# Three expert stages: the first streamed transfer in two halves, gather and gate interleaved at the head, and a rounding moved from GpSimd to VectorE

## The chip, the cores and the metric

The kernel runs on one core of one Trainium2 chip. The metric is the device time of one launch in microseconds, median of three runs. A second number, the span, is the time from the first to the last instruction in one profiled execution.

## The reference, cut to what matters

Two layers of one model and one layer of a second are applied to 256 tokens of width 1024. Each layer ends in a mixture of 16 experts, and these three mixtures move nearly all the bytes. Everything is float32.

```python
# layers 0 and 1: softmax router, best group of 4 experts by its top 2, top 2 in it; d_expert = 1024
out[t] += gate[t, e] * (silu(x[t] @ w_gate[e]) * (x[t] @ w_up[e])) @ w_down[e]      # 16 experts, 2 per token
# last layer: a router for 4 groups and one for 4 experts in each; d_ff = 512
for g in range(4):
    hid = silu(t @ w_gate[g]) * (t @ w_up[g]) * combine[:, g]                       # 2 of 16 are not zero
    out = out + hid @ w_down[g]
```

Ahead of each mixture stand attention, projections, a norm and the router. An expert of the first two layers has 3 x 4 MB of weights, one of the last layer 3 x 2 MB.

## The kernel before

**Tokens are gathered by matmul.** The router gives each token a slot in its experts. `mark(g)` on VectorE writes a 0/1 matrix `pick` for a group of experts (2 in the first two stages, 4 in the last; 64 slots each). `gather(g, part, to)` on TensorE multiplies the token rows by `pick`, which leaves the chosen tokens, transposed, in a PSUM bank; `tokens(g, part, of)` on ScalarE copies the bank to SBUF and raises the semaphore `xe`. In the first two stages a group has two parts (8 matmuls of 128 columns each, for four of the eight 128-row chunks of the width). In the last stage it has four parts (8 matmuls of 256 columns each, for two chunks), and the tokens go in as two rounded halves, `x_hi` (ScalarE, L1554) and `x_lo = x - x_hi` (GpSimd, L2297), which replaces `x` in place.

**The weights are streamed in pieces of 2 MB** by SyncE's queue into 6 places of a ring and 3 or 4 further places in working memory. A piece is half of a matrix in the first two stages (4 chunks of 1024 columns) and a whole matrix in the last (8 chunks of 512 columns). The order is gate of expert 0; then for each expert e: up of e, gate of e+1, down of e. A piece can be loaded when the piece that lay in its place before has been used: TensorE raises `used` with the last matmul of each piece and `load` on SyncE waits for that count (L2329 to L2342). The places are full when a stage starts, and the first transfer that has to wait for a piece of the same stage waits for piece 0, the first of expert 0's gate.

**The head of a stage on TensorE**, before the loop over experts, is written out by hand. `up("gate", g_bank, 0, chunks)` is the gate product of expert 0 for some chunks; it raises `used` when it has passed the last chunk of a piece.

```python
# first two stages                            # last stage
gather(0, 0, m_bank)                          gather(0, 0, m_bank); gather(0, 1, y_bank); gather(0, 2, u_bank)
gather(0, 1, y_bank)                          wait xe >= 2
wait xe >= 1                                  up("gate", g_bank, 0, range(2))
up("gate", g_bank, 0, range(4))   # piece 0   gather(0, 3, m_bank)
gather_next(-1)                               up("gate", g_bank, 0, range(2, 4))
up("gate", g_bank, 0, range(4, 8))            wait xe >= 4; up("gate", g_bank, 0, range(4, 8))   # piece 0 ends
```

**The router of the last stage** is a chain: norm on VectorE (L1639), turning of the tokens on TensorE (L501) with copies by ScalarE (L1258) and VectorE (L2173), logits (L611), then `route_2` on VectorE (L1808 to L1834) with two exponentials on ScalarE (L1316, L1317) in it, the slot positions on TensorE (L616 to L620, raised after `chosen`, L1826), slots on VectorE (L1761), `mark(0)` (L1854), and the first gather (L706). `keep_going` (L606) issues matmuls whose result nobody reads. In the lists below, a float32 matmul can have two records, so its count is then twice that of the instructions.

Of the kernel before, what the change touches and what calls it, by code (L numbers as in the profile page):

```python
# [35 lines left out]
RAW = RING  # L36
# [91 lines left out]
def build(nc, a, out):  # L128
    from contextlib import ExitStack
    with ExitStack() as ctx:  # L130
# [170 lines left out]
        class Pass:  # L301
# [5 lines left out]
            def __init__(self, wg, wu, wd, width, n0, slots, before, more, joining=()):  # L307
# [13 lines left out]
                for i in range(self.pieces):  # L321
# [5 lines left out]
                    self.landed.append(16 * uses[place])  # L327
                self.uses = {m: self.place.count(m) for m in order}
# [7 lines left out]
                                pick=TC * E // self.group, pickg=2 * E, gathered=E, xe=E, pick_turned=E // 2 if pairs else E, pickT=E // 2 if pairs else E, scattered=4, shift=1, piece=16 * self.pieces // RAW, tail=16)  # L336
# [96 lines left out]
        def _(pe):  # L433
# [254 lines left out]
            def experts(ph, p, first, end, closing=False):  # L688
# [9 lines left out]
                def gather(g, part, to):  # L698
# [4 lines left out]
                    for c in range(n):  # L703
# [4 lines left out]
                    ins.then_inc(sem("gathered"), 1)  # L708

                def piece(matrix, e, q):  # L710
                    i = ph.at(matrix, e, q)
                    pe.wait_ge(*ph.there(i, B))
                    return ph.room(i)
# [7 lines left out]
                def up(matrix, to, e, chunks):  # L721
                    per = PIECE // ph.width
                    for c in chunks:
# [5 lines left out]
                        if b == per - 1:  # L729
                            ins.then_inc(sem("used"), 1)  # L730

# [82 lines left out]
                if first == 0 and ph.group == 4:  # L814
# [422 lines left out]
        def _(act):  # L1237
# [309 lines left out]
            for j in range(0, DC, 4):  # L1547
                empty(xT[:, j:j + 4, 0:P], "xT")
            took[0] += 1
            empty(xT[:, 4:8, P:2 * P], "xT")  # L1550
            took[0] += 2
            for c in range(TC):
                act.wait_ge(S("norm"), NORM_AT["ffn"] - TC + 1 + c)
                act.copy(x_hi[:, c, :], x[:, c, :]).then_inc(S("x_hi"), 1)  # L1554
# [12 lines left out]
        def _(dve):  # L1567
# [635 lines left out]
        def _(pool):  # L2203
# [91 lines left out]
            for c in range(TC):  # L2295
                pool.wait_ge(S("x_hi"), c + 1)
                pool.tensor_tensor(x_lo[:, c, :], x[:, c, :], x_hi[:, c, :].bitcast(F32), ALU.subtract).then_inc(S("x_lo"), 1)  # L2297
# [114 lines left out]
```

## Time and profile before

| | |
|---|---|
| device time, median of 3 runs | 1779.5 us (1777.12 to 1779.89) |
| the profiled execution | 1779.17 us, span 1777.4 us |
| granted TensorE clock, mean | 0.993 of full speed |
| busy share | PE 96%, VectorE 18%, ScalarE 16%, GpSimd 4% |
| first stage: first gather, end of the last expert | 135.7 us, 577.6 us |
| second stage | 714.6 us, 1158.1 us |
| last stage | 1551.5 us, 1769.2 us |

A matmul counts as busy while it waits behind another in the array, so the 96% doesn't say that TensorE is the bound. What to read instead is who waits for whom, and the bytes per second that the DMA engines move.

### The profile page before, as it was taken

To read this page: it belongs to the slowest core of one execution; us is meant where nothing else is said; L and a number is where in the kernel's file an instruction comes from. 1 tells how busy PE (TensorE), PEld (TensorE's weight loads), DVE (VectorE), ACT (ScalarE), POOL (GpSimd) and SP (SyncE) were. 2 spreads that over 40 slices of the span, in tenths; PEclk is the share of its full clock that TensorE was granted. 3 is DMA by queue.
4 is the path that set the end of the run, shared out by engine and by line. 5 is a ranking of instruction groups with operands and counts; after the bars stand their busy time and mean duration, and the time that the engine had idled before them with its cause. 6 is when DMAs were issued, how large, how long until landed. Compare 5 with 4: busy or idle time off the path is not lost.

```text
span 1777.4 us, 18894 instructions
## 1 busy us (share of the span) xinstructions
PE 1704.5 (96%) x8254; PEld 863.1 (49%) x8254; DVE 320.9 (18%) x754; ACT 284.8 (16%) x535; POOL 64.7 (4%) x92
## 2 busy tenths in 40 slices
PE   8999999989988999999998998999999999999997
PEld 7764443333433776444333343356654454565653
DVE  1340000000000335000000000031113132322222
ACT  2301110101010222111010101123140110122212
POOL 4000000000000101000000000050000000100000
PEclk9999999999999999999999999999999999899999
DMA  9878999999999927899999999994333425389996
GB/s 329 298 282 361 428 427 428 427 428 427 427 426 417 370 100 281 348 430 426 427 428 428 427 427 426 418 332 160 142 132 130 164 95 240 139 342 426 425 425 254
DMA packets 84499, 597.40 MB, mean 336 GB/s; under 512 B 5720, under 2 KB 14672, under 8 KB 51376
## 3 DMA queue, kind: packets, MB, share of 16 engines
q1 hardware_dynamic: 80848, 586.35, 80.9%
q0 software_dynamic: 3552, 9.65, 1.7%
q8 instruction: 72, 1.18, 0.3%
q14 instruction: 27, 0.22, 0.0%
HBM read 594.93 MB, written 1.05 MB: 335 GB/s over the span
## 4 chain that ended last, share of the span: by engine, by line
PE 65%; issue 18%; DMA 15%; DVE 1%; ACT 1%; POOL 0%; SPq 0%; DVEq 0%; POOLq 0%
PE psum L718 28%; PE psum L509 15%; DMA ring<-in_w_gate_dram 10%; PE psum L541 8%; DMA ring<-in_w_up_dram 4%; PE psum L706 3%; PE psum L751 2%; PE psum L548 2%; PE psum L571 1%; PE psum L667 1%; PE psum L584 1%; PE psum L599 1%; PE psum L501 1%; PE psum L772 1%; PE psum L611 0%
## 5 line engine op out<-in xcount | busy, mean ns | idle before, releaser
L718 PE MATMUL psum<-ring,xT 128*64 128x512 f32 (+1 forms) x2048 | 424.2, 562 | 34.4 <-DMA ring<-in_w_up_dram 17.1
L718 PEld LDWEIGHTS psum<-ring,xT 128*64 128x64 f32 x2048 | 146.9, 138 | 284.4 <-issue 252.6
L509 PE MATMUL psum<-ring,xT 128*128 128x512 f32 x592 | 258.5, 593 | 2.2 <-DVE work L2059 1.5
L718 PE MATMUL psum<-ring,work 128*64 128x512 f32 x1056 | 234.9, 593 | 2.4 <-ACT work L1361 1.4
L509 PEld LDWEIGHTS psum<-ring,xT 128*128 128x128 f32 x592 | 111.1, 190 | 136.9 <-issue 133.5
L1909 DVE TENSOR_TENSOR work<-work,psum 128x512 f32<-128x512 f32 (+1 forms) x48 | 43.5, 906 | 639.4 <-PE psum L718 639.4
L718 PEld LDWEIGHTS psum<-ring,work 128*64 128x64 f32 x1056 | 74.9, 137 | 147.2 <-issue 137.3
L541 PE MATMUL psum<-xT,ring 128*128 128x256 f32 x512 | 113.3, 380 | 1.5 <-DVE xT L1600 1.5
L1361 ACT COPY work<-psum 128x512 f32<-128x512 f32 (+1 forms) x48 | 24.7, 514 | 525.5 <-PE psum L772 525.5
L541 PEld LDWEIGHTS psum<-xT,ring 128*128 128x128 f32 x512 | 96.1, 190 | 15.0 <-DVE xT L1600 1.9
L1258 ACT ACTIVATE work<-psum 128x512 f32<-128x512 f32 (+1 forms) x88 | 50.8, 590 | 241.8 <-PE psum L509 122.9
L509 PE MATMUL psum<-ring,work 128*128 128x512 f32 x176 | 77.1, 594 | 1.3 <-DVE work L1600 0.7
L2257 POOL TENSOR_TENSOR rstd<-var,con 128x1 f32<-128x1 f32 (+1 forms) x19 | 17.0, 892 | 1669.9 <-DVE var L1614 1336.2
L718 PE MATMUL psum<-work,xT 128*64 128x512 f32 (+1 forms) x416 | 76.6, 513 | 0.0
L751 PE MATMUL psum<-work 64*128 64x512 f32 x256 | 63.6, 615 | 1.4 <-ACT work L1373 1.4
L706 PE MATMUL psum<-work,x 128*128 128x128 f32 x512 | 62.3, 275 | 0.0
L706 PEld LDWEIGHTS psum<-work,x 128*128 128x128 f32 x512 | 59.7, 192 | 1.7 <-issue 1.6
L509 PEld LDWEIGHTS psum<-ring,work 128*128 128x128 f32 x176 | 33.2, 190 | 42.1 <-issue 40.3
L1373 ACT COPY work<-psum 128x512 f32<-128x512 f32 x32 | 18.7, 585 | 204.2 <-PE psum L718 204.2
L1862 DVE TENSOR_SCALAR work<-con,slot_main,gates 128x128 f32<-128x128 f32 x64 | 19.3, 343 | 174.7 <-PE psum L779 174.7
L718 PEld LDWEIGHTS psum<-work,xT 128*64 128x64 f32 x416 | 29.0, 137 | 40.0 <-issue 33.7
L718 PE MATMUL psum<-ring,prm 128*64 128x256 f32 x384 | 45.6, 391 | 2.4 <-DMA ring<-in_w_exp_up_dram 2.4
(274 smaller groups left out, 1279.8 us busy)
## 6 DMA issues: line engine op xcount, KB each, us to landing
ring<-in_w_gate_dram SPq DMA_DIRECT2D x53, 2048.0 KB, 22.3
ring<-in_w_up_dram SPq DMA_DIRECT2D x53, 2048.0 KB, 24.6
ring<-in_w_down_dram SPq DMA_DIRECT2D x52, 2048.0 KB, 23.5
ring<-in_w_in_dram SPq DMA_DIRECT2D x16, 2048.0 KB, 9.4
ring<-in_w_exp_up_dram SPq DMA_DIRECT2D x16, 2048.0 KB, 21.1
ring<-in_w_exp_down_dram SPq DMA_DIRECT2D x11, 2048.0 KB, 22.8
work<-in_w_gate_dram SPq DMA_DIRECT2D x9, 2048.0 KB, 16.2
work<-in_w_exp_gate_dram SPq DMA_DIRECT2D x9, 2048.0 KB, 17.9
```

What stands on the lines that cost most here:

```text
L501: ins = pe.transpose(b[:, c * P:(c + 1) * P], tile_of(src, t)[:, (4 * j + c) * P:(4 * j + c + 1) * P], ident)
L509: ins = pe.matmul(b[:, cols_at[0]:cols_at[1]], lhsT=lhsT(c), rhs=rhs(c), start=(c == order[0]), stop=(c == order[-1]))
L541: ins = pe.matmul(b[:, cc * T:(cc + 1) * T], lhsT=w[:, c, f:f + P], rhs=act[:, c, :], start=(c == 0), stop=(c == k - 1))
L548: ins = pe.matmul(b[:, t * n:(t + 1) * n], lhsT=act[:, c, t * P:(t + 1) * P], rhs=w[:, c, :], start=(c == 0), stop=(c == k - 1))
L706: ins = pe.matmul(to[:, c * width:(c + 1) * width], lhsT=src[:, t, at:at + P], rhs=pick[:, t, :], start=(k == 0), stop=(k == len(terms) - 1))
L718: ins = pe.matmul(to[part * CAP:(part + 1) * CAP, 0:n], lhsT=lhsT, rhs=w[:, half * n:(half + 1) * n], start=first, stop=last)
L751: ins = pe.matmul(psum[2 * t + half], lhsT=pickT[rows_h, t, :], rhs=y[rows_h, :], start=(e == 0 and not ph.more and ph is not phases[-1]), ...
L1258: act.activation(dst, src, func, **kw).then_inc(S(product + "_a"), 1)
L1361: act.copy(hT[:, 0:F], y_bank[:, 0:F]).then_inc(sem("hT"), 1)
L1373: act.copy(y, y_bank).then_inc(sem("y"), 1)
L1862: dve.tensor_scalar(pickg[:, c, :], iota, ph.slots[:, c, e:e + 1], gates[:, c, e:e + 1], ALU.is_equal, ALU.mult).then_inc(sem("pickg"), 1)
L1909: dve.tensor_tensor(by_rows(h[:, 0:F], j), in_order(silu[:, 0:F], j), in_order(u_bank[:, 0:F], j), ALU.mult).then_inc(sem("h"), 1)
```

## The change

It has four parts. (1) The transfer that takes piece 0's place (its number is `split`) is made in two halves of 1 MB: the first when TensorE has used the first half of piece 0 (a new semaphore `half`), the second when it has used all of it. TensorE waits for both before it uses the piece. (2) In the head of the first two stages, `gather(0, 1)` is cut into two times 4 matmuls, with the gate product of chunks 0 and 1 between them. (3) In the head of the last stage, the gate product of chunks 0 and 1 moves ahead of `gather(0, 2)`, and that of chunks 2 and 3 ahead of `gather(0, 3)`. (4) `x_lo` is computed by VectorE, and ScalarE makes `x_hi` ahead of its last copy of turned tokens, not behind it.

```diff
+                self.split = self.last.index(0)
...
-                def gather(g, part, to):
+                def gather(g, part, to, first=0, end=None):
...
-                    for c in range(n):
+                    for c in range(first, end or n):
...
-                    ins.then_inc(sem("gathered"), 1)
+                    if end is None:
+                        ins.then_inc(sem("gathered"), 1)
...
+                    if i == ph.split and not ph.more:
+                        pe.wait_ge(sem("early"), B["early"] + 16)
...
+                        elif b == per // 2 - 1 and ph.at(matrix, e, q) == 0 and not ph.more:
+                            ins.then_inc(sem("half"), 1)
...
+                    pe.wait_ge(sem("xe"), plus(1, B["xe"]))
+                    up("gate", g_bank, 0, range(2))
                     gather(0, 2, u_bank)
                     pe.wait_ge(sem("xe"), plus(2, B["xe"]))
-                    up("gate", g_bank, 0, range(2))
+                    up("gate", g_bank, 0, range(2, 4))
                     gather(0, 3, m_bank)
-                    up("gate", g_bank, 0, range(2, 4))
                     pe.wait_ge(sem("xe"), plus(4, B["xe"]))
...
-                    gather(0, 1, y_bank)
+                    gather(0, 1, y_bank, 0, 2)
                     pe.wait_ge(sem("xe"), plus(1, B["xe"]))
-                    up("gate", g_bank, 0, halves[0])
+                    up("gate", g_bank, 0, range(2))
+                    gather(0, 1, y_bank, 2)
+                    up("gate", g_bank, 0, range(2, 4))
                     gather_next(-1)
...
+            def rounded_off(c):
+
+                dve.wait_ge(S("x_hi"), c + 1)
+                dve.tensor_tensor(x_lo[:, c, :], x[:, c, :], x_hi[:, c, :].bitcast(F32), ALU.subtract).then_inc(S("x_lo"), 1)
+
+            rounded_off(0)
+            turned_twice = lent[0] + 1
             b = borrow()
             dve.tensor_copy(xT[:, 0:4, P:2 * P], b.rearrange("p (a b) -> p a b", a=4)).then_inc(S("xT_v"), 1)
+            dve.wait_ge(S("a_full"), turned_twice)
+            rounded_off(1)
             count = route_2(3)
...
-            for c in range(TC):
-                pool.wait_ge(S("x_hi"), c + 1)
-                pool.tensor_tensor(x_lo[:, c, :], x[:, c, :], x_hi[:, c, :].bitcast(F32), ALU.subtract).then_inc(S("x_lo"), 1)
...
+                    if early:
+                        sp.dma_start(ph.room(i)[:, 0:2048], half(0)).then_inc(sem("early"), 16)
+                        sp.wait_ge(sem("used"), B["used"] + 1)
+                        sp.dma_start(ph.room(i)[:, 2048:], half(1)).then_inc(sem("piece%d" % ph.place[i]), 16)
```

TensorE at the head of the first stage, before. L548 is the end of a projection, L706 a gather, L718 a product of `up`:

```order
L548 MATMUL psum<-ring,work 128x256 x4
L706 MATMUL psum<-work,x 128x128 x16
L718 MATMUL psum<-ring,xT 64x512 x8
L706 MATMUL psum<-work,x 128x128 x8
L718 MATMUL psum<-ring,xT 64x512 x16
```

The same place in the changed kernel (a gather is now L707, a product L722):

```order
L549 MATMUL psum<-ring,work 128x256 x4
L707 MATMUL psum<-work,x 128x128 x12
L722 MATMUL psum<-ring,xT 64x512 x4
L707 MATMUL psum<-work,x 128x128 x4
L722 MATMUL psum<-ring,xT 64x512 x4
L707 MATMUL psum<-work,x 128x128 x8
L722 MATMUL psum<-ring,xT 64x512 x16
```

Four gather matmuls moved behind the first half of the gate product of piece 0. The instructions up to the end of piece 0 (16 gather, 8 gate) are the same, and so are those up to the end of the next piece.

SyncE's transfers at the head of the first stage, before. The last row ahead of the pair of gate pieces waits for the stage before; each of the pair waits for `used`:

```order
L2342 DMA prm<-in_w_up_dram 128x4096
L2342 DMA ring<-in_w_up_dram 128x4096
L2342 DMA ring<-in_w_gate_dram 128x4096 x2
L2342 DMA ring<-in_w_down_dram 128x4096
L2342 DMA work<-in_w_down_dram 128x4096
```

And in the changed kernel:

```order
L2368 DMA prm<-in_w_up_dram 128x4096
L2368 DMA ring<-in_w_up_dram 128x4096
L2363 DMA ring<-in_w_gate_dram 128x2048
L2365 DMA ring<-in_w_gate_dram 128x2048
L2368 DMA ring<-in_w_gate_dram 128x4096
L2368 DMA ring<-in_w_down_dram 128x4096
L2368 DMA work<-in_w_down_dram 128x4096
```

The first gate piece became two transfers; the second is one transfer as before, and stands behind both.

VectorE ahead of the last stage's router, before. L1639 is the norm, L2173 the copy of turned tokens, L1808 and on the router:

```order
L1639 SCALAR_TENSOR_TENSOR x<-work,rstd,prm 128x64x8 x2
L2173 COPY xT<-psum 128x4x128
L1808 TENSOR_TENSOR rt<-psum,br 128x2x20
L1812 TENSOR_REDUCE rsm<-rt 128x2
```

And in the changed kernel:

```order
L1648 SCALAR_TENSOR_TENSOR x<-work,rstd,prm 128x64x8 x2
L2185 TENSOR_TENSOR x_lo<-x,x_hi 128x1024
L2190 COPY xT<-psum 128x4x128
L2185 TENSOR_TENSOR x_lo<-x,x_hi 128x1024
L1817 TENSOR_TENSOR rt<-psum,br 128x2x20
L1821 TENSOR_REDUCE rsm<-rt 128x2
```

The two subtractions stand around the copy, ahead of the router's first instruction.

## Rows read from the trace of the kernel before

**Rows 1.** The page: bytes moved in 40 slices, and the gate transfers

```profile
GB/s 329 298 282 361 428 427 428 427 428 427 427 426 417 370 100 281 348 430 426 427 428 428 427 427 426 418 332 160 142 132 130 164 95 240 139 342 426 425 425 254
...
ring<-in_w_gate_dram SPq DMA_DIRECT2D x53, 2048.0 KB, 22.3
```

**Rows 2.** The chain that ended last: start us, us, what (x counts records)

```profile
135.74 3.57 PE psum L706 x32
...
142.89 1.98 PE psum L706 x16
...
531.28 25.57 DMA ring<-in_w_up_dram
```

**Rows 3.** Timeline of the DMA queue, first stage's head: two issues in one row

```profile
142.93 5.89 SPq L2342 DMA_DIRECT2D ring<-in_w_gate_dram  x2
```

**Rows 4.** Stretches of 1 us, first stage's head: busy time, PEclk, DMA share, GB/s

```profile
145.00:146.00 1.00, 1.00 (x6) 0.29 (x4) 0.00 (x0) 0.98 (x2) 0.00 (x0) 1.00 1.17 442
...
149.00:150.00 1.00, 1.00 (x6) 0.29 (x4) 0.00 (x0) 0.10 (x1) 0.00 (x0) 1.00 1.22 311
150.00:151.00 1.00, 1.00 (x8) 0.42 (x6) 0.00 (x0) 0.00 (x0) 0.00 (x0) 1.00 0.54 180
```

**Rows 5.** Timeline of ScalarE, first stage's head

```profile
137.56 0.58 ACT L1329 COPY xT<-psum 128x512 f32<-128x512 f32 x1 [1.20 <-PE psum L706]
```

**Rows 6.** Timeline ahead of the last stage: start us, us, engine, operation [idle before]

```profile
1540.30 4.66 POOL L2297 TENSOR_TENSOR x_lo<-x,x_hi 128x1024 fp32r<-128x1024 f32 x2 [5.41 <-ACT x_hi L1554]
...
1541.21 4.52 PE L606 MATMUL psum<-con 128*128 128x512 f32 x6
1541.40 0.20 DVE L1808 TENSOR_TENSOR rt<-psum,br 128x40 f32<-128x40 f32 x1 [2.46 <-PE psum L611]
...
1541.92 0.75 DVE L1816 TENSOR_SCALAR rsm<-rt,rsm 128x4 f32<-128x4 f32 x1
...
1542.67 2.31 DVE L1816 TENSOR_SCALAR rsm<-rt,rsm 128x4 f32<-128x4 f32 x1
...
1545.15 0.23 ACT L1316 ACTIVATE rt<-rt 128x32 f32<-128x32 f32 x1 [2.69 <-DVEq L1820]
...
1547.80 0.19 DVE L1826 TENSOR_TENSOR sel<-rt,rsm 128x32 f32<-128x32 f32 x1
...
1548.14 0.37 PE L616 MATMUL psum<-sel,con 128*128 128x16 f32 x2 [2.41 <-DVE sel L1826]
...
1550.15 0.19 DVE L1761 SCALAR_TENSOR_TENSOR rt<-psum,sel 128x32 f32<-128x32 f32 x1 [0.86 <-PE psum L620]
...
1551.50 0.65 PE L706 MATMUL psum<-pick,x_hi 128*128 128x256 f32 x1
```

**Rows 7.** Groups of VectorE by line and shape: count, busy us, mean ns

```profile
L2152 DVE TENSOR_TENSOR work<-work,prm 128x1024 f32<-128x1024 f32 x2 | 2.3, 1216 | 0.0
...
L1614 DVE TENSOR_SCALAR var<-mv 128x1 f32<-128x1 f32 x10 | 1.5, 154 | 0.3
```

**Rows 8.** Stretches of 2 us around the last stage's router

```profile
1542.00:1544.00 2.00, 2.00 (x3) 0.70 (x3) 2.00 (x3) 0.47 (x1) 2.00 (x2) 0.50 0.00 0
...
1550.00:1552.00 2.00, 2.00 (x5) 0.89 (x5) 1.74 (x9) 0.00 (x0) 0.00 (x0) 0.50 0.00 0
...
1554.00:1556.00 2.00, 2.00 (x14) 2.00 (x13) 0.00 (x0) 0.85 (x2) 0.00 (x0) 0.65 0.00 0
```

**Rows 9.** Timeline, last stage's head: gates of chunks 2 to 7, copy of part 3

```profile
1558.47 2.81 PE L718 MATMUL psum<-ring,xT 128*64 128x256 f32 x24
1558.58 0.58 ACT L1329 COPY xT<-psum 128x512 f32<-128x512 f32 x1 [1.57 <-PE psum L706]
```

**Rows 10.** Timeline of the DMA queue, last stage's head

```profile
1561.32 0.38 SPq L2342 DMA_DIRECT2D ring<-in_w_exp_down_dram  x1
1566.08 0.33 SPq L2342 DMA_DIRECT2D ring<-in_w_exp_up_dram  x1
1571.43 0.33 SPq L2342 DMA_DIRECT2D work<-in_w_exp_gate_dram  x1
```

**Rows 11.** Timeline of TensorE, end of the last stage

```profile
1742.05 7.09 PE L718 MATMUL psum<-ring,prm 128*64 128x256 f32 x48 [2.39 <-DMA ring<-in_w_exp_up_dram]
```

More of the change, by code:

```diff
@@ L335, in __init__ @@
                 self.per = dict(used=self.pieces, silu=E, h=E, t_full=E, hT=E, y=2 * E if pairs else E, y_lo=2 * E if pairs else 0, slot_gate=E // 2 if pairs else 0,
-                                pick=TC * E // self.group, pickg=2 * E, gathered=E, xe=E, pick_turned=E // 2 if pairs else E, pickT=E // 2 if pairs else E, scattered=4, shift=1, piece=16 * self.pieces // RAW, tail=16)
+                                pick=TC * E // self.group, pickg=2 * E, gathered=E, xe=E, pick_turned=E // 2 if pairs else E, pickT=E // 2 if pairs else E, scattered=4, shift=1, piece=16 * self.pieces // RAW, tail=16, half=1, early=16)
                 times = MORE if more else 1
@@ L1548, in _ @@
                 empty(xT[:, j:j + 4, 0:P], "xT")
+            for c in range(TC):
+                act.wait_ge(S("norm"), NORM_AT["ffn"] - TC + 1 + c)
+                act.copy(x_hi[:, c, :], x[:, c, :]).then_inc(S("x_hi"), 1)
             took[0] += 1
@@ L1551, in _ @@
             took[0] += 2
-            for c in range(TC):
-                act.wait_ge(S("norm"), NORM_AT["ffn"] - TC + 1 + c)
-                act.copy(x_hi[:, c, :], x[:, c, :]).then_inc(S("x_hi"), 1)
             routed(3)
@@ L2294, in _ @@
             root("ffn")
-            for c in range(TC):
-                pool.wait_ge(S("x_hi"), c + 1)
-                pool.tensor_tensor(x_lo[:, c, :], x[:, c, :], x_hi[:, c, :].bitcast(F32), ALU.subtract).then_inc(S("x_lo"), 1)
             root("final")
@@ L2326, in load @@
                     i = ph.at(matrix, e, q)
-                    if ph.last[i] >= 0:
+                    early = i == ph.split and not ph.more
+                    if early:
+                        sp.wait_ge(sem("half"), B["half"] + 1)
+                    elif ph.last[i] >= 0:
                         sp.wait_ge(sem("used"), plus(ph.last[i] + 1, B["used"]))
@@ L2339, in load, with half @@
                     src = src.rearrange("(b p j) n -> p b (j n)", p=P, j=j)
-                    if i < ph.pieces - 1 or ph.more:
+                    def half(k):
+                        return src[:, k] if src.shape[1] > 1 else src[:, 0, k * 2048:(k + 1) * 2048]
+                    if early:
+                        sp.dma_start(ph.room(i)[:, 0:2048], half(0)).then_inc(sem("early"), 16)
+                        sp.wait_ge(sem("used"), B["used"] + 1)
+                        sp.dma_start(ph.room(i)[:, 2048:], half(1)).then_inc(sem("piece%d" % ph.place[i]), 16)
+                    elif i < ph.pieces - 1 or ph.more:
                         dst = ph.room(i).rearrange("p (b n) -> p b n", b=src.shape[1])
@@ L2343, in load @@
                     else:
-                        for half, name in enumerate(("piece%d" % ph.place[i], "tail")):
-                            part = src[:, half] if src.shape[1] > 1 else src[:, 0, half * 2048:(half + 1) * 2048]
-                            sp.dma_start(ph.room(i)[:, half * 2048:(half + 1) * 2048], part).then_inc(sem(name), 16)
+                        for k, name in enumerate(("piece%d" % ph.place[i], "tail")):
+                            sp.dma_start(ph.room(i)[:, k * 2048:(k + 1) * 2048], half(k)).then_inc(sem(name), 16)
                 for q in range(ph.nq):
```

## The prediction

> **What bounds the kernel now.** I read the bytes in 40 slices first. Long stretches stand at 425 to 428 GB/s, in each of the three expert stages; between them it falls to 100 to 160 [rows 1]. So the mixtures are limited by the weight stream and what lies between them by something else. The chain of waits says the same: late in the first stage TensorE stands 25.57 us before a piece of up [rows 2]. A stage that is bound by its stream ends when the last piece lands, and that is set by the moment from which the stream no longer pauses. A transfer that starts earlier is worth something only if that moment moves.
>
> That moment has to be found at the head. In the first stage SyncE issues the transfer into piece 0's place at 142.93 us, and the next, which waits for piece 1, at 142.93 + 5.89 - 0.33 = 148.49 us, the row being two issues of 0.33 us [rows 3]. The first transfer reaches the full rate in the stretch that begins at 145.00, some 2.07 us after its issue. In the two stretches from 149 to 151 us the engines move 311 and 180 GB/s, against 427 [rows 1, 4]. That is (427 - 311 + 427 - 180) x 1 us = 0.36 MB, or 0.85 us of the stream, lost: the first transfer is done and the second, due at its full rate at 148.49 + 2.07 = 150.56 us, is not there yet. After that TensorE frees pieces faster than the stream fills them. So the stream of this stage is held by the **second** transfer, which waits for piece 1, and the first is early already.
>
> **The last stage's head.** VectorE's router chain holds everything there. Two instructions on 4 columns take 0.75 and 2.31 us, where such a one takes 0.154 us [rows 6, 7]. GpSimd's two subtractions run from 1540.30 to 1544.96 us. If they are equal, the first ends at 1542.63; the two slow instructions end at 1542.67 and 1544.98. VectorE is let go when GpSimd is done, twice [rows 6]. That is a block, not a lower speed. The Trainium skill, "SBUF — State Buffer", section "Who interferes with whom", has it as an exclusive lock of a port pair that VectorE and GpSimd share, which a `tensor_scalar` can take and a reduction doesn't; by that rule, too, the block goes when GpSimd has nothing to do, and the row agrees.
>
> **The change, part by part.**
>
> *Halves.* The first half's issue comes after 12 of 16 gather matmuls and half of the gate product of piece 0. Two gathers take 3.57 us, and the gate product 142.89 - 135.74 - 3.57 = 3.58 us [rows 2]. So it is issued at 135.74 + 2.68 + 1.79, about 140.3 us with a change of operand, 2.6 us earlier than now. 1 MB is 1.05 / 0.427 = 2.45 us of the stream [rows 1]. But the second half is issued at about 143.1, both are done near 147.5, and the engines then stand until the next transfer at 148.49 + 2.07. The pause of 0.85 us becomes one of about 3.2 us, and the end of the stream doesn't move. Gain 0; if the pause that I read is not one, up to 2.45 us a stage. I take 0, since the 0.36 MB are missing in the row.
>
> *Interleaving, first two stages.* No instruction is added, but TensorE changes once more from gather to gate and back. One gather behind a gate product takes 1.98 us, against 3.57 / 2 = 1.79 for one of two in a row [rows 2]: 0.19 us for a change. That delays piece 1, so the stream, by **0.2 us a stage, 0.4 us in all**; bounds 0 and 0.4 a stage. The new wait of the gate product for the first token copy costs nothing: that copy ends at 137.56 + 0.58 = 138.14 us [rows 5], and the 12 gather matmuls at 138.4. That cover is 0.3 us; without it the wait would add directly. What queues behind it on TensorE is the rest of the gather and the gate. The copy of part 1 comes some 2 us later than now, but has the 1.79 us of chunks 2 and 3 over its 0.58 us.
>
> *Rounding on VectorE.* It removes GpSimd's 4.66 us and adds two subtractions of 128 x 1024. The nearest row with both inputs in SBUF takes 1.216 us [rows 7]. VectorE is idle 2.46 us between its copy and the router's first instruction, which waits for TensorE's logits at 1541.40 [rows 6]; the second subtraction has its place there. The first lies ahead of the copy, behind the norm, where it waits for ScalarE, and may delay the copy by 0.1 to 0.2 us; the logits wait for ScalarE's copy as well, which ends later. Cost 0; with no cover at all 2.4 us. ScalarE's casts move ahead of its copy, into time in which it waits for turned tokens: 0.
>
> What it gives: without the block the two slow instructions and those between end about 0.4 us after 1541.92 instead of at 1545.06, so the exponentials start at 1542.4 instead of 1545.15, **2.7 us** earlier [rows 6]. `chosen` comes at 1547.99 - 2.73 = 1545.26 us. TensorE isn't ready much before, as its idle matmuls end at 1541.21 + 4.52 = 1545.73 (modelled; the last starts 1.4 us before) [rows 6]. They run slowly: the granted clock is 0.50, the 1.2 GHz level, from 1542 to 1544, behind the logits of 20 columns [rows 8]. So the positions start at 1545.4 to 1545.7, and are 2.4 to 2.7 us early. They end by 1550.15 now; part of them falls into a second stretch at half clock, that still shows at 1550 and lasts to about 1555.4, as 1554 to 1556 has 0.65 [rows 8]. Started earlier they should run at 2.4 GHz throughout and win up to 0.7 us more. The first gather, at 1551.50 now, comes **2.4 to 3.4 us** early; I take 3.3, as the clock should rise from the same idle matmuls at the same time.
>
> *Interleaving, last stage.* One more change of operand, 0.2 us. And part 3 of the tokens now has no gate product over its copy: the copy starts at 1558.58, with the end of its gather, and takes 0.58 us [rows 9]. Now chunks 2 and 3 lie over it; in the changed kernel TensorE stands for it, some 0.6 us with the signals. Behind that wait is the rest of piece 0, so every later piece. **+0.8 us**, bounds 0.5 and 1.0.
>
> *Does the stream follow?* The transfers that wait for pieces 0, 1 and 2 are issued at 1561.32, 1566.08 and 1571.43 [rows 10]; less 0, 4.9 and 9.8 us of stream (2.10 MB / 0.427 each [rows 1]) that is 1561.32, 1561.18 and 1561.63. The third holds the stream, so the half transfer gives nothing here either, and all three move with TensorE: 3.3 - 0.8 = 2.5 us earlier. At the end TensorE stands 2.39 us before a piece of up at 1742.05 [rows 11], so the end follows the stream.
>
> **Sum:** 0.4 - 3.3 + 0.8 = -2.1 us. The profiled execution took 1779.17 us, 0.3 below the median of 1779.5; so 1777.1 for it, and **1777.4 us** as a median. That is 0.12%. About 0.2%, 3.6 us, is what a measurement of this kernel can tell from no change.
>
> **The rivals.**
>
> 1. *The early halves do start the stream earlier.* It needs the transfer behind piece 1 not to be what holds the stream, against the two stretches of [rows 4]. Then each of the first two heads gives 2.45 us and the last 0.3 more: 1779.5 - 4.9 - 2.4 = 1772.2 us. "DMA: Bandwidth & Descriptors" of the Trainium skill, section "Rules for kernel authors", advises to issue a DMA early so that its fixed cost overlaps; by that rule alone this would be the case. Chance 0.12.
> 2. *The clock is kind.* The gathers of the last stage run from 1551.50 to 1555.4, 3.9 us, at half clock now [rows 6, 8]. With TensorE no longer idle for 2.41 us before the positions [rows 6], the clock may stay up: 1.9 us more, 1775.5 us. Against it: positions of 16 columns are as light as the logits. Chance 0.12.
> 3. *Slower, the router is not freed.* If the slow instructions are slow for another reason, or VectorE's subtractions end up in the chain, nothing is gained, and 0.4 + 0.8 remains: 1780.7 us. It decides from the point at which the saving in the router is under 1.2 us. Against it are two ends within 0.05 us of GpSimd's. Chance 0.08.
> 4. *Slower by over 0.2%, the clock falls in the last head.* The new wait for the copy of part 3 could start another stretch at 1.2 GHz in the gate products, each us of which costs 0.5 us. It decides, for 3.6 us slower, at (3.6 + 2.1) / 0.5 = 11.4 us at half clock more than now; at 12 us it gives 1783.4. Chance 0.05.
>
> **How the numbers follow.** My forecast has 0.63, the rivals 0.12, 0.12, 0.08 and 0.05. The range leaves out rivals 1 and 4 (0.17) and holds the others with their bounds: 1773.5 to 1781.0 us. Faster by over 0.2% (below 1775.9) are rival 1 and most of rival 2, with a little of the forecast's own spread: 0.25. Slower by over 0.2% is rival 4: 0.05. Within: 0.70.
>
> **What the changed kernel would show.** The first half issued near 140.3 us and the second near 143.1; the next at 148.7, and the DMA engines nearly idle for some 3 us before 150.7. The same pattern at the second head. VectorE's instruction on 4 columns at 0.15 us each, and the first gather near 1548.2. TensorE idle some 0.6 us ahead of chunk 4 of the last stage's first gate. The end of the first stage's last expert 0.2 us later than before, that of the last stage 2.1 us earlier. I am wrong if the first stage ends over 1 us earlier, if the router keeps its 3 us, or if the clock's stretches fall otherwise.

## The result, and the profile after

The changed kernel takes **1771.9 us** (median of 7 runs, 1771.3 to 1773.3) against 1777.2 us for the kernel before (median of 7, 1775.9 to 1779.9). The ratio is 0.9972, 95% interval 0.9962 to 0.9982: some 5.0 us faster, 0.28%. Forecast were 1777.4 us and a range down to 1773.5, so the prediction was wrong: the gain is more than twice the one worked out. Of the 5.5 us between 1777.4 and 1771.9, 2.3 are the base: the forecast started from 1779.5, the median of three runs, and seven runs have 1777.2. The other 3.2 are gain that the sum lacked. The profiled execution took 1773.19 us, span 1771.5, against 1779.17 and 1777.4, which is 5.98 and 5.9 us less.

The page of the changed kernel, bytes in 40 slices:

```profile
GB/s 330 299 284 357 428 427 428 427 428 427 426 428 417 373 115 267 348 428 427 428 428 427 426 429 427 420 331 189 142 108 131 166 119 206 174 335 425 425 424 268
```

The plateaus are those of [rows 1]; the second and third expert stage begin slightly earlier. Nothing in this row tells of 5 us.

**The first stage's head** did nearly what was forecast. The DMA queue's timeline, changed kernel (start us, us, engine, what), and stretches of 1 us behind it (busy time by engine, granted clock, DMA share, GB/s):

```profile
140.08 0.33 SPq L2363 DMA_DIRECT2D ring<-in_w_gate_dram  x1
143.03 0.33 SPq L2365 DMA_DIRECT2D ring<-in_w_gate_dram  x1
148.60 0.33 SPq L2368 DMA_DIRECT2D ring<-in_w_gate_dram  x1
```

```profile
148.00:149.00 1.00, 1.00 (x8) 0.39 (x6) 0.00 (x0) 0.39 (x1) 0.00 (x0) 1.00 0.37 156
149.00:150.00 1.00, 1.00 (x6) 0.29 (x4) 0.00 (x0) 0.20 (x1) 0.00 (x0) 1.00 0.90 205
150.00:151.00 1.00, 1.00 (x8) 0.32 (x6) 0.00 (x0) 0.00 (x0) 0.00 (x0) 1.00 0.67 197
151.00:152.00 1.00, 1.00 (x8) 0.40 (x6) 0.00 (x0) 0.00 (x0) 0.00 (x0) 1.00 0.90 377
```

The first half is issued 2.85 us earlier than the whole transfer of [rows 3], the second at nearly the same time as that one. The next transfer is not earlier. Counted from the first gather (135.57 us before, 135.33 now) it is issued 13.27 us behind it and not 12.92, so 0.35 us later. The pause of [rows 4] is wider: three stretches at 156 to 205 GB/s where there were two at 311 and 180. The end of the first stage's last expert moved from 577.62 to 576.94 us, 0.68 earlier, of which 0.25 was there at the first gather.

**The router.** Timeline of the changed kernel, all engines, against [rows 6]:

```profile
1530.87 2.04 DVE L1648 SCALAR_TENSOR_TENSOR x<-work,rstd,prm 128x512 f32<-128x512 f32 x2 [0.65 <-POOL rstd L2276]
...
1537.52 1.22 DVE L2185 TENSOR_TENSOR x_lo<-x,x_hi 128x1024 fp32r<-128x1024 f32 x1
...
1540.27 5.47 PE L607 MATMUL psum<-con 128*128 128x512 f32 x6
1540.48 0.20 DVE L1817 TENSOR_TENSOR rt<-psum,br 128x40 f32<-128x40 f32 x1 [1.74 <-PE psum L612]
...
1541.00 0.23 DVE L1825 TENSOR_SCALAR rsm<-rt,rsm 128x4 f32<-128x4 f32 x1
...
1541.22 0.23 DVE L1825 TENSOR_SCALAR rsm<-rt,rsm 128x4 f32<-128x4 f32 x1
...
1541.61 0.23 ACT L1325 ACTIVATE rt<-rt 128x32 f32<-128x32 f32 x1 [2.36 <-DVEq L1829]
...
1544.27 0.19 DVE L1835 TENSOR_TENSOR sel<-rt,rsm 128x32 f32<-128x32 f32 x1
...
1545.53 0.45 PE L617 MATMUL psum<-sel,con 128*128 128x16 f32 x2
...
1548.54 0.36 PE L707 MATMUL psum<-pick,x_hi 128*128 128x256 f32 x1 [0.51 <-DVE pick L1863]
```

The instructions on 4 columns take 0.23 us, not 0.75 and 2.31. From the router's first instruction to the exponentials are 1.13 us, where there were 3.75: the 2.6 us of the forecast. But `chosen` is ready at 1544.46 and the positions begin at 1545.53, since the six idle matmuls run from 1540.27 to 1545.74 at half clock. Stretches of 2 us, changed kernel:

```profile
1540.00:1542.00 2.00, 2.00 (x5) 1.09 (x5) 1.00 (x8) 0.33 (x2) 0.00 (x0) 0.50 0.00 0
...
1544.00:1546.00 2.00, 2.00 (x6) 0.97 (x5) 1.59 (x10) 0.00 (x0) 0.00 (x0) 0.50 0.00 0
1546.00:1548.00 2.00, 2.00 (x10) 1.20 (x10) 0.74 (x4) 0.00 (x0) 0.00 (x0) 0.93 0.00 0
...
1550.00:1552.00 2.00, 2.00 (x17) 1.33 (x16) 0.00 (x0) 0.93 (x2) 0.00 (x0) 1.00 0.00 0
1552.00:1554.00 2.00, 2.00 (x17) 1.34 (x16) 0.00 (x0) 0.59 (x1) 0.00 (x0) 1.00 0.00 0
1554.00:1556.00 2.00, 1.32 (x12) 1.04 (x13) 0.76 (x2) 0.94 (x2) 0.00 (x0) 1.00 0.61 127
```

In [rows 8] the gathers ran at 0.50 until past 1554. The trace's clock records give the edges: before, the clock stood at 1.2 GHz from 1541.74 to 1545.15 us and from 1548.56 to 1555.39; in the changed kernel from 1539.45 to 1546.28. Now there is one stretch at 1.2 GHz instead of two, and the gathers run at 2.4 GHz.

**The last stage's head**, TensorE and then the DMA queue, changed kernel:

```profile
1555.68 1.95 PE L722 MATMUL psum<-ring,xT 128*64 128x256 f32 x16 [0.68 <-ACT xT L1338]
```

```profile
1553.89 0.33 SPq L2363 DMA_DIRECT2D ring<-in_w_exp_down_dram  x1
1557.67 0.33 SPq L2365 DMA_DIRECT2D ring<-in_w_exp_down_dram  x1
1562.42 0.33 SPq L2368 DMA_DIRECT2D ring<-in_w_exp_up_dram  x1
1567.78 0.33 SPq L2368 DMA_DIRECT2D work<-in_w_exp_gate_dram  x1
```

The wait for the copy of part 3 is there: 0.68 us ahead of chunk 4. The transfers behind pieces 1 and 2 are issued 3.66 and 3.65 us earlier than in [rows 10]. The last piece of the stage lands **5.98** us earlier (see below). So over 2 us are gained behind the issue, where the forecast had nothing.

**The share that lands last.** A transfer of 2 MB raises its semaphore by 16 increments, and the trace has the time of each. The piece can be used at the sixteenth. Two transfers, worked out from these events (issue; first increment; last; difference):

```
transfer behind piece 2, before:    1571.43  1578.43  1581.24  2.81
transfer behind piece 2, changed:   1567.78  1574.61  1575.90  1.29
last piece of the stage, before:    1736.64  1755.70  1761.46  5.76
last piece of the stage, changed:   1732.98  1751.85  1755.48  3.63
```

The mean rate is the same 425 GB/s in both. What differs is how far the slowest of the 16 engines lags. The difference arises at the head and then stays. Counted from the piece that takes piece 0's place, the spread before is 4.15 to 4.28 us from the eighth piece to the 34th, then 5.8 to 5.9. In the changed kernel it is 2.08 to 2.15 from the eighth to the 28th, then 2.8 and 3.6 to 3.7.

The head can be seen in stretches of 1 us. A transfer's data begin to move some 2 us behind its issue. The one behind piece 1 is issued at 1566.08 us before, at 1562.42 in the changed kernel. The stretches ahead of its data, first before, then changed:

```profile
1567.00:1568.00 1.00, 1.00 (x11) 0.54 (x8) 0.00 (x0) 0.00 (x0) 0.00 (x0) 1.00 1.02 434
1568.00:1569.00 1.00, 1.00 (x12) 1.00 (x9) 0.40 (x1) 0.37 (x1) 0.00 (x0) 1.00 1.09 401
```

```profile
1562.00:1563.00 1.00, 1.00 (x12) 0.71 (x10) 0.50 (x1) 0.00 (x0) 0.00 (x0) 1.00 0.00 0
1563.00:1564.00 1.00, 1.00 (x12) 0.43 (x7) 0.11 (x1) 0.00 (x0) 0.00 (x0) 1.00 1.05 213
```

Before, the transfer comes behind a stream at the full rate; now no engine moves anything for 1 us ahead of it.

The Trainium skill, "DMA: Bandwidth & Descriptors", section "Why a DMA increments its semaphore by 16 and not by 1", says that the engines finish independently and only the full 16 means that all data landed. The trace agrees, with 1.29 to 5.76 us between them.

### The profile page after: what moved, and what is told of

Its sections match the earlier page's. It is cut to its first block, busy times and chain, and to the rows that moved or that the text cites. A ratio compares the mean times of both kernels' runs of the same rounds, so it can differ in the third digit from the quotient of the medians.

```text
span 1771.5 us, 18898 instructions
## 1 busy us (share of the span) xinstructions
PE 1701.2 (96%) x8254; PEld 860.5 (49%) x8254; DVE 320.1 (18%) x756; ACT 285.2 (16%) x535; POOL 60.0 (3%) x90
## 4 chain that ended last, share of the span: by engine, by line
PE 65%; issue 18%; DMA 15%; DVE 1%; ACT 0%; POOL 0%; SPq 0%; POOLq 0%; DVEq 0%
PE psum L722 28%; PE psum L510 15%; DMA ring<-in_w_gate_dram 13%; PE psum L542 8%; PE psum L707 2%; PE psum L757 2%; PE psum L549 2%; DMA ring<-in_w_up_dram 1%; PE psum L572 1%; PE psum L668 1%; PE psum L585 1%; PE psum L600 1%; PE psum L778 1%; PE psum L502 1%; DMA ring<-in_w_mem_k_dram 0%
## 5 line engine op out<-in xcount | busy, mean ns | idle before, releaser
L722 PE MATMUL psum<-ring,xT 128*64 128x512 f32 (+1 forms) x2048 | 423.2, 560 | 36.0 <-DMA ring<-in_w_up_dram 15.7
L722 PEld LDWEIGHTS psum<-ring,xT 128*64 128x64 f32 x2048 | 145.6, 137 | 284.4 <-issue 249.1
L722 PE MATMUL psum<-ring,work 128*64 128x512 f32 x1056 | 234.6, 593 | 1.8 <-ACT work L1370 1.4
L722 PEld LDWEIGHTS psum<-ring,work 128*64 128x64 f32 x1056 | 75.1, 137 | 146.2 <-issue 139.0
L722 PE MATMUL psum<-work,xT 128*64 128x512 f32 (+1 forms) x416 | 76.6, 513 | 0.0
L707 PE MATMUL psum<-work,x 128*128 128x128 f32 x512 | 62.8, 276 | 0.0
L707 PEld LDWEIGHTS psum<-work,x 128*128 128x128 f32 x512 | 59.8, 192 | 3.3 <-issue 3.2
L722 PEld LDWEIGHTS psum<-work,xT 128*64 128x64 f32 x416 | 29.0, 137 | 40.0 <-issue 33.7
L722 PE MATMUL psum<-ring,prm 128*64 128x256 f32 x384 | 44.2, 381 | 1.2 <-DMA ring<-in_w_exp_gate_dram 1.2
```

What stands on the lines that cost most here:

```text
L707: ins = pe.matmul(to[:, c * width:(c + 1) * width], lhsT=src[:, t, at:at + P], rhs=pick[:, t, :], start=(k == 0), stop=(k == len(terms) - 1))
L722: ins = pe.matmul(to[part * CAP:(part + 1) * CAP, 0:n], lhsT=lhsT, rhs=w[:, half * n:(half + 1) * n], start=first, stop=last)
```

## The experiments

The theory after the result: (A) the router was freed of GpSimd as forecast; (B) the clock in the last head falls otherwise; (C) the half transfer in the last stage is worth 1.5 to 2 us, through the slowest share. Rivals: the halves give their gain in the first two stages; the gain is the clock's alone; the interleaving gives something. The kernel before ran beside each.

**Parts alone.** `e1_round` has part 4 only, `e2_halves` part 1, `e3_mix` parts 2 and 3, `e4_halves_mix` parts 1 to 3; each is the kernel before with these hunks of the change's diff and no others.

> The kernel before with part 4 alone (rounding on VectorE, ScalarE's casts earlier). All theories: the two slow instructions of the router go to about 0.2 us each, the first gather of the last stage comes 2.4 to 3.4 us early, and the whole is 2.5 to 4 us faster (ratio 0.9977 to 0.9986). If the router was slow for another reason: ratio 1.000.

> The kernel before with part 1 alone (the transfer in two halves, heads in the old order). By my forecast the transfer behind piece 1 holds the stream and nothing is gained: ratio 1.000, first stage's end within 0.2 us. Theory of the slowest share: a piece has landed only when the last of its 16 shares has, the share that lags has no pause at the head, so work given to it earlier counts: 0.3 to 0.6 us in each of the first two stages and 1 us or more in the last, ratio 0.9985 to 0.9992, with less time between first and last share in the middle of the stages. Rival, chance of layout: lag comes only from where instruction fetches fall, so the share spread at the head is as before and the ratio lies anywhere within 0.9985 to 1.0015.

> The kernel before with parts 2 and 3 alone (heads interleaved, whole transfer). My forecast: 0.2 us later in each of the first two stages, 0.8 us later in the last, ratio 1.0007. The slowest-share theory says the same, as the first transfer is issued at the same piece end as before, so it can only be later by 0.1 to 0.9 us. A ratio under 0.9995 would speak for chance of layout.

> Parts 1 to 3 without the rounding. My forecast: 1.2 us slower, ratio 1.0007. Slowest share: parts 1 to 3 give what the whole change gives beyond the router's 3 us, 1 to 3 us, ratio 0.9983 to 0.9994, and more than part 1 alone, since the half is issued 1 to 2 us earlier than there.

Measured, with 95% intervals: 0.9972 (0.9963 to 0.9982), 0.9987 (0.9978 to 0.9996), 1.0003 (0.9994 to 1.0012) and 0.9991 (0.9982 to 1.0000). The rounding carries most; the halves alone about 0.13%, 2.3 us; the interleaving gives nothing, and its 0.5 us is under what these intervals tell. `e1_round` gained more than was expected of it, 5.0 us and not 2.5 to 4. `e4_halves_mix` was expected to gain more than `e2_halves` and did not. The slowest-share theory had also expected 0.3 to 0.6 us from the halves in each of the first two stages; the table below shows none.

**`e5_no_mix`**: the change with both heads in their old order. It has what `e3_mix` leaves out. Its hunk for the last stage's head is that of `e11_old_head_last` below.

```diff
-                    gather(0, 1, y_bank, 0, 2)
+                    gather(0, 1, y_bank)
                     pe.wait_ge(sem("xe"), plus(1, B["xe"]))
-                    up("gate", g_bank, 0, range(2))
-                    gather(0, 1, y_bank, 2)
-                    up("gate", g_bank, 0, range(2, 4))
+                    up("gate", g_bank, 0, halves[0])
...
```

> The changed kernel with the heads in the old order (parts 1 and 4 alone). From the traces so far, interleaving the last head costs 1.1 us at the issue behind piece 1 (12.80 to 13.89 us after the first gather) and the halves give 1.5 us in the last stage with or without it. So this one should be about 1 us faster than the whole change: ratio to before 0.9955 to 0.9970, the transfer behind piece 1 issued 12.8 us after the first gather and landed 8.1 to 8.6 us later. Rival, my forecast of equal halves and wholes: 0.9972, as the rounding alone.

Measured: 0.9967 (0.9956 to 0.9979), median 1771.6. The ratio is in the expected range, but the interval holds 0.9972 too. The issue behind piece 1 came 13.77 us after the first gather, not 12.8, with a stretch at half clock from 1547.06 to 1550.47 us.

**`e6_keep5`**: the kernel before with more idle matmuls ahead of the positions, to take away TensorE's idle 2.41 us of [rows 6].

```diff
-            keep_going(3, psum[7])
+            keep_going(5, psum[7])
```

> The kernel before with 5 idle matmuls in place of 3 ahead of the slot positions, nothing else: the router keeps its block, TensorE no longer stands still ahead of the positions. If the standing still is what costs the clock, the gathers of the last stage run at full clock and the issue behind piece 1 comes 12.8 and not 14.6 us after the first gather: 1 to 1.8 us faster, ratio 0.9989 to 0.9996. If the clock was kept by the earlier time of the router alone, 14.6 stays and the ratio is 1.000.

Measured: 0.9994 (0.9985 to 1.0003). The added matmuls ran at full clock and ended early (ten records in 4.54 us), so the idle time stayed: 2.40 us. It is inconclusive on what sets the clock. Its head was 1.5 us shorter all the same: the idle matmuls were not slowed, and the stretch at half clock from 1548.47 to 1551.88 us was shorter.

**`e7_pool_early`**: the kernel before; GpSimd still does the subtractions, but ScalarE casts earlier, as in the change. This parts "who computes" from "when".

```diff
...
+            for c in range(TC):
+                act.wait_ge(S("norm"), NORM_AT["ffn"] - TC + 1 + c)
+                act.copy(x_hi[:, c, :], x[:, c, :]).then_inc(S("x_hi"), 1)
             took[0] += 1
             empty(xT[:, 4:8, P:2 * P], "xT")
             took[0] += 2
-            for c in range(TC):
...
+                if c == 1:
+                    pool.wait_ge(S("a_full"), turned_twice[0])
                 pool.tensor_tensor(x_lo[:, c, :], x[:, c, :], x_hi[:, c, :].bitcast(F32), ALU.subtract)
```

> The kernel before with ScalarE's casts moved ahead of its last copy, as in the change, but the rounding left on GpSimd (its second subtraction waits for the turned tokens). GpSimd's 4.7 us then start about 3 us earlier and end near 1541.9. Block by GpSimd: the first instruction on 4 columns ends with GpSimd's second subtraction, 0.5 to 1 us late, the second takes 0.2 us, and the first gather comes 1.5 to 2.2 us early. If VectorE was slow for another reason, its two instructions still take 0.75 and 2.31 us.

Measured: 0.9978 (0.9969 to 0.9989). Timeline of `e7_pool_early`:

```profile
1538.80 4.67 POOL L2301 TENSOR_TENSOR x_lo<-x,x_hi 128x1024 fp32r<-128x1024 f32 x2 [2.20 <-ACT x_hi L1552]
...
1543.11 0.20 DVE L1809 TENSOR_TENSOR rt<-psum,br 128x40 f32<-128x40 f32 x1 [2.45 <-PE psum L612]
...
1543.63 0.23 DVE L1817 TENSOR_SCALAR rsm<-rt,rsm 128x4 f32<-128x4 f32 x1
...
1543.85 0.23 DVE L1817 TENSOR_SCALAR rsm<-rt,rsm 128x4 f32<-128x4 f32 x1
```

GpSimd ends at 1543.47 and the first instruction on 4 columns starts at 1543.63: both take 0.23 us, with GpSimd's work unchanged at 4.67 us. The expectation had GpSimd end inside the first of them; it ended ahead of both. So the block in [rows 6] is by overlap in time. Moving the subtraction earlier is as good as moving it to VectorE, as far as these runs tell: from norm to issue both `e1_round` and this kernel take 28.86 us. It is also what the exclusive lock of "SBUF — State Buffer" in the Trainium skill, section "Who interferes with whom", would make of it.

**`e8_fetch`**: the change with 2000 semaphore increments on GpSimd during the last stage, which its sequencer has to fetch as code. Nobody waits for them but the last norm's work on GpSimd.

```diff
             root("ffn")
+            pool.wait_ge(phases[2].sem("gathered"), phases[2].before["gathered"] + 2)
+            for _ in range(2000):
+                pool.sem_inc(S("idle"), 1)
             root("final")
```

> The changed kernel with 2000 semaphore increments on GpSimd's queue in the last stage, where it has nothing to do: no data, only some 8 more instruction fetches of 16 KB. If a fetch sets back the one DMA engine that serves it by about 1 us and a piece has landed only with its last share, the spread between first and last share grows in the last stage and the last piece lands 0.5 to 4 us later with the first share unchanged. If the spread has another source, the ratio is that of the change, 0.997, and the spread at the end stays near 3.6 us.

Measured: 1.0012 (1.0003 to 1.0021), median 1779.6, some 7 us above the change; 0.5 to 4 us were expected. The page, part 3, of the changed kernel and then of `e8_fetch` (queue, kind, packets, MB, share):

```profile
q14 instruction: 27, 0.22, 0.0%
```

```profile
q14 instruction: 42, 0.34, 0.1%
```

15 packets of 8 KB more, 0.12 MB beside 597. The first share of the last piece lands at 1751.10 us, no later than in the changed kernel (1751.85); the last at 1760.53 instead of 1755.48. So the profile shows 5.8 us more of spread; the rest of the 7 us was not traced. The single shares tell who lags. For the piece whose first share lands at 1696.95 us, the 15th share comes 2.21 us later, as in the changed kernel (2.1), and the 16th another 7.27 us later, where it was 0.01. One share in 16, so one engine, carries the added lag. The spread grows from 2.3 us in steps, one for about each added packet (some 10 us apart), and stops growing about when these packets stop, at 1704.7. The 15 packets took 5.5 us by themselves. The code takes no bandwidth to speak of, but falls on one DMA engine, and the piece waits for the slowest. The increments run over the same time, 1549.97 to 1710.96 us, so a kernel that has them without the fetches was not tested; they are evenly spaced and the growth is not. In the changed kernel itself the spread rises from 2.77 to 3.64 us between two pieces, while a code packet of 16 KB, from 1717.22 on, held an engine for 1.09 us. Most of the stage's other code packets raised nothing.

**Where the halves work.** `e9_whole_last` keeps them in the first two stages only, `e10_whole_first` in the last only.

```diff
-                self.split = self.last.index(0)
+                self.split = self.last.index(0) if width == 1024 else -1     # e9; e10: width == 512
```

In `e10_whole_first` the count of `early` is adapted as well.

> The changed kernel, but the last stage's first transfer is whole again (halves only in the first two stages). Slowest share: in the last stage the transfer behind piece 2 lands 9.6 to 9.8 us after its issue, as in the three kernels without halves, and not 8.1 to 8.3, as in those with them; 1 to 2 us slower than the whole change, ratio to before 0.9975 to 0.9988. My forecast of the halves: no difference, ratio 0.9972.

> The changed kernel, but the first transfers of the first two stages are whole again (halves only in the last). The traces with and without halves show the last piece of these stages landed 436.0 to 436.7 us after the first gather in either case, the lead of the head being used up by later lag. So no difference from the whole change: ratio 0.9965 to 0.9980, and the same 436.0 to 436.7. If the halves counted in each stage, some 0.5 us a stage would be lost and it would be 437 or more.

Measured: 0.9980 (0.9971 to 0.9989) and 0.9978 (0.9969 to 0.9987). Both lose a little to the whole change, within the intervals; by their times alone neither expectation is confirmed. The traces are sharper; see the table.

**`e11_old_head_last`** undoes part 3, and **`e12_whole_change`** is the change again, beside it on one chip.

```diff
                     gather(0, 1, y_bank)
-                    pe.wait_ge(sem("xe"), plus(1, B["xe"]))
-                    up("gate", g_bank, 0, range(2))
                     gather(0, 2, u_bank)
                     pe.wait_ge(sem("xe"), plus(2, B["xe"]))
-                    up("gate", g_bank, 0, range(2, 4))
+                    up("gate", g_bank, 0, range(2))
                     gather(0, 3, m_bank)
+                    up("gate", g_bank, 0, range(2, 4))
```

> The changed kernel with the last stage's head in the old order, and nothing else undone. If interleaving there costs 1.1 us that nothing pays back, the issue behind piece 1 comes 12.8 us after the first gather (13.8 with a stretch at half clock) and the kernel is 0.5 to 1.2 us faster than the whole change beside it. If the earlier first half pays it back, the two are equal.

> The whole change once more, beside the kernel with the old last head on the same chip. Ratio to before 0.9965 to 0.9980; the issue behind piece 1 of the last stage 13.9 us after the first gather, the last piece 206.7 to 207.2 us after it.

Measured: 0.9964 (0.9951 to 0.9978), median 1771.65, and 0.9974 (0.9964 to 0.9984), median 1772.98. Without part 3 the ratio is the lowest seen, but the intervals overlap.

**The timed runs in pairs.** Each part can be read from pairs of kernels that differ in it, as differences of the ratios times 1777 us. Rounding: 5.0 (`e1_round`), 3.4 (the change against `e4_halves_mix`), 3.6 (`e5_no_mix` against `e2_halves`), and 3.9 for `e7_pool_early`. Halves: 2.3 (`e2_halves`), 2.1 (`e4_halves_mix` against `e3_mix`), 0.9 (`e5_no_mix` against `e1_round`), 1.4 (the change against `e9_whole_last`). Interleaving costs 0.5 (`e3_mix`), 0.7 (`e4_halves_mix` against `e2_halves`), 0.9 (the change against `e5_no_mix`) and, part 3 alone, 1.8 (`e12_whole_change` against `e11_old_head_last`). One such difference is uncertain by 1.6 us or more, but for each part all have the same sign.

**All profiled executions, last stage.** Norm: start of the first norm instruction. Each kernel was profiled once. Then four legs in us: norm to first gather; first gather to the issue of the transfer behind piece 1; from there to the first share of the stage's last piece; from the first to the last share. The last column is that landing.

| kernel | norm | gather | issue | first share | spread | landed |
|---|---|---|---|---|---|---|
| before | 1532.21 | 19.29 | 14.58 | 189.62 | 5.76 | 1761.46 |
| e3, mix | 1531.04 | 19.09 | 15.84 | 189.52 | 5.58 | 1761.07 |
| e6, keep 5 | 1531.31 | 18.70 | 13.66 | 189.79 | 4.38 | 1757.84 |
| e2, halves | 1530.99 | 19.68 | 13.57 | 189.49 | 3.44 | 1757.17 |
| e4, halves + mix | 1531.35 | 19.70 | 15.11 | 189.36 | 3.76 | 1759.28 |
| e1, rounding | 1532.49 | 16.06 | 12.80 | 189.80 | 5.59 | 1756.74 |
| e7, GpSimd early | 1533.90 | 16.06 | 12.80 | 189.87 | 4.97 | 1757.60 |
| e9, whole in last | 1531.66 | 16.17 | 14.64 | 189.45 | 4.45 | 1756.37 |
| e5, rounding + halves | 1532.25 | 16.06 | 13.77 | 189.29 | 3.67 | 1755.04 |
| e10, whole in first two | 1532.73 | 16.05 | 13.87 | 189.32 | 3.55 | 1755.52 |
| e11, old last head | 1531.93 | 17.67 | 12.80 | 189.45 | 4.34 | 1756.19 |
| e12, the change again | 1531.32 | 17.66 | 13.88 | 189.47 | 3.48 | 1755.81 |
| the change | 1530.87 | 17.67 | 13.89 | 189.42 | 3.63 | 1755.48 |
| e8, code fetched | 1531.74 | 16.05 | 13.89 | 189.42 | 9.43 | 1760.53 |

- *Halves in the last stage.* From issue to the last landing (first share and spread together) are 192.87 to 193.79 us in the seven kernels that have them (e8 left out), mean 193.1, and 193.90 to 195.39 in the six that don't, mean 194.8. The groups don't overlap, though only 0.1 us lies between them: **1.7 us**, 1.4 of it in the spread and 0.3 in the first share. Four timed pairs, 0.9 to 2.3 us, agree.
- *Halves in the first two stages.* From first gather to the last landing are 435.7 to 436.8 us in all but two (437.5 in `e5_no_mix`, 437.8 in `e7_pool_early`), mean 436.3 with halves (the change 436.02 and 436.03) and 436.5 without (before 436.09 and 436.31). They give nothing that can be told. The norm column, which holds all that went before, has mean 1531.5 with and 1532.3 without, each with a range of 1.3 us or more.
- *Interleaving.* In the first two stages the transfer behind piece 1 is issued 13.27 us after the first gather in all eight kernels that interleave there, and 12.92 or 12.93 in the six that don't: 0.35 us later. It does not show at the last landing.
- *Rounding.* Norm to gather is 3.2 us shorter in e1, e5, e7, e8 and e10, 3.1 in e9, but 1.6 in the change, e11 and e12, where the half clock lies over the end of the logits and the six idle matmuls.
- *Clock in the head.* At full clock throughout the issue leg is 12.80 in the old order and 13.88 in the new: the old order has 14.58 in the kernel before. What TensorE did ahead of the slot positions divides the 14 traces. In seven it stood idle there: before, e3, e4 and e6 (2.4 us), e2 (4.1), e5 and e9 (1.5). In all of these a stretch at 1.2 GHz, 3.4 or 6.8 us long, began in or behind the idle time and lay over the positions, the gathers or both. In the other seven, with idle matmuls up to the positions, no such stretch began, and the gathers ran at 2.4 GHz. This is how they go together and not a proof, as no run took the idle time away alone.

## Why the prediction was wrong, by its own steps

The 5.98 us of the two profiled executions are, from the table: 1.34 ahead of the norm, 2.31 from the norm to the issue (33.87 to 31.56), 0.20 to the first share, 2.13 in the spread.

*What bounds the kernel.* Right: the end follows the stream and the stream TensorE's head. The last stage's first share follows the issue by 189.3 to 189.9 us in all 14 profiles.

*Halves, first two stages: 0.* Right: issues at 140.08, 143.03 and 148.60 for 140.3, 143.1 and 148.7, a wider pause, and no gain at the stage's end that the 14 profiles can tell. Rival 1 fell. In the one trace of the change the first stage's end was 0.4 us earlier, counted from its first gather, and not 0.2 later; that is within what kernels without halves scatter.

*Halves, last stage: "gives nothing here either".* **This step failed.** It compared the three issues by the mean rate of 16 engines, 4.9 us a piece. A piece counts when its slowest share is there. With the first MB out of the way early, the transfer behind piece 1 finds engines that stand still (0 GB/s from 1562 to 1563 us), and those behind pieces 1 and 2 land 8.55 and 8.12 us after their issue instead of 9.37 and 9.81. The lag that they don't take over stays saved for 190 us, as the spread shows: 4.15 us and now 2.08 at the eighth piece, 5.76 and now 3.63 at the last. At the eighth piece the other kernels have 2.9 to 4.1 us without halves and 2.1 to 2.9 with. That a full stream leaves the slowest engine no slack to catch up is the reading of this, not a test. In the first two stages a lead is there at the head too (8.21 for 8.75 us behind the issue; over the first two stages of all traces a mean of 8.4 with halves and 9.1 without, though four of the twelve heads without have 8.0 to 8.3), and is lost in later lags over 436 us: that they are as long with as without is measured, how it gets lost is read from few collisions with code packets and not settled. In the last stage it was worth 1.7 us.

*Rounding and router: −3.3.* The block was read rightly, and its 2.7 us came (2.6). The clock in the same term was mis-sized twice. It was to rise "at the same time": in the change the idle matmuls took 5.47 us, not 4.52, and the logits 0.4 more, so the first gather gained 1.6 us, not 3.3 (3.2 where the clock was kind). The gathers were left at half clock: they run at full, 1.8 us that only rival 2 had (14.58 against 12.80, the old order at full clock). The two errors cancel nearly, by luck: 1.6 + 1.8 = 3.4. Over the timed pairs the term is 3.4 to 5.0 us, mean 4.0, so 3.3 was low by 0.7. An instruction on 4 columns takes 0.23 us and not 0.15; that is under 0.1 us each.

*Interleaving.* Predicted +0.8 in the last stage; measured 1.08 at the issue (12.80 to 13.88, four kernels beside three). The wait of 0.68 us was right (0.6). The change of operand was mis-sized: forecast at 0.2 us, it costs 0.35 at the issue in each of the first two stages, where nothing else delays the issue, and with 0.68 that gives 1.03 of the 1.08. In the first two stages the forecast carried 0.2 us on to the end; none is seen there.

*The rest.* 1.34 us were there before the norm. The norm column scatters by 3.0 us over kernels whose code ahead of it differs only in parts 1 and 2, so this is not put down to the change. Without it the profiles differ by 4.6 us. By the ratios it is 5.0 us, and 4.6 for `e12_whole_change`.

*The rivals.* The clock's kindness (2) came true in its size, 1.8 us, and in its condition, TensorE no longer idle before the positions; it was partly taken back by the idle matmuls. Neither slower case came: the router was freed, and no further stretch at half clock appeared in the last head.

So the sum should have read: rounding and clock −3.4 (the change, `e12_whole_change`) to −5.0 us (33.87 to 28.86, `e1_round` and `e7_pool_early`), interleaving +1.1, halves −1.7, together −4.0 to −5.6 us. The measured 5.0 lies in it. Against the forecast of 2.1, the missing 2.9 us are 1.7 for the halves, some 0.7 for the rounding and the clock (mean of the timed pairs) and 0.4 for the first two stages, less 0.3 more for the interleaving of the last; the 0.4 us left are within the noise. How often each placing of the half clock comes in the timed runs isn't known, as only one execution of each kernel was profiled, the kernel before too.

## What to carry to other kernels

A stream of large transfers is used at the pace of its slowest share, so read when the last of a transfer's increments lands, not only the mean GB/s: a pause that is moved ahead of the stream can be worth microseconds at its end, and code fetched meanwhile costs them. A short VectorE instruction on the critical chain that takes ten times its usual time, with an end equal to GpSimd's, is a sign of a block, and `e7_pool_early` is the way to test it; here moving GpSimd's work out from under it was enough. Take the granted clock of a short serial section as a spread and not as a number: here the same instructions took 16.05 or 17.67 us.

## What the runs showed of the hardware that was not expected

- Between the first and last of a transfer's 16 increments lay 0.3 us in an empty queue, and 4.6 to 6.5 us at the end of a stage of 436 us at 428 GB/s. Within a stage the spread stands still for 100 us and more and grows in steps.
- Fifteen more code packets of 8 KB made a kernel 7 us slower, mostly through a spread of 9.4 us instead of 3.6, with the first share unmoved and one share of the 16 late.
- Behind the light logits the clock stood at 1.2 GHz for 3.4 or 6.8 us at a time, in one or two stretches, and their place moved by microseconds between kernels with the same instructions there: over the idle matmuls (the change), over the positions and gathers (`e5_no_mix`), or over both (before). The stretch over positions and gathers came in the seven traces in which TensorE stood idle ahead of them (1.5 to 4.1 us), and began in no other. What places the first was not found, and `e6_keep5`, the one try, did not remove the idle time.
